# A two-layer decoder step: layer 1's sample products behind a piece of projection, the last unit's transposes in other banks, its residual rows loaded early

## The chip, the cores and the metric

One NeuronCore of one Trainium2 chip. The metric is the device time of one launch in microseconds (us). TensorE (PE, with its weight loads PEld), VectorE (DVE), ScalarE (ACT), GpSimd (POOL) and the DMA-issuing SyncE (SP) each work through a queue of their own, in order, and wait on semaphores.

## What is computed

One inference step of a trunk of two layers, in fp32, for a prompt of 16 meta tokens and 1024 tokens and for 8 samples of one token each, with the same weights. Layer 0 mixes by gated linear attention, layer 1 by Mamba-2 SSD. The part that matters here is layer 1:

```python
proj = (h @ w_in)                                    # z, x|B|C, dt
xbc = silu(conv(xbc)); dt = softplus(dt_raw + dt_bias)
# per chunk, per group:
y = einsum(cb, lmat * dt, x) + einsum(Cm, S) * exp(acum)
S = exp(a_last) * S + einsum(Bm, w, x)
y = (y + d_skip * x) * silu(z)                       # then RMS norm by group
out = y @ w_out
x = x + rmsnorm(out) * post_norm
```

For the samples S is an input (8 samples, 32 heads of 64 x 128), and the new S an output. The outputs are both y, and all new states.

## The kernel before

The 1048 columns (24 of samples and meta tokens, then 8 steps of 128 tokens) form two groups G: steps 0 to 4 and 5 to 8. Layer 1's 32 heads form four units u of eight heads. The run goes through (L, G, u). While one unit is scanned, PE does the projections of the next; in (1, 1, 3) none are left. A projection piece is 24 matmuls, in four parts of six (L1265); every weight tile comes by DMA, is split by ACT into a high part (L735, L742) and by DVE into a low part (L749, L751).

`Plan.skeleton` writes one list of tasks in order; `("fill", x)` stands for the next parts of projection. `program` walks this list once for each engine, and each engine emits its share of a task, so the list is the order within every queue, and semaphores are all there is between queues. `ev(u, s)` numbers the events (unit, step).

For an event the list has, among others: `decay` (ACT, L2049 to L2061), `scan` (PE L2213, L2216, L2223; DVE L2234 to L2256, of which L2248 is the skip product d_skip * x), `gates` (PE L2265 transposes z), `norm` (DVE L2272 multiplies by z), `inputs` of the next event, `products` of the event before (PE L720, 24 matmuls; DVE L1892 adds them to y_acc), `turn` (PE L2289 transposes y; ACT L2298 makes yt_hi, DVE L2304 yt_lo) and `square` (ACT L2281; POOL L2029, L2032). PSUM bank SU holds the new state's increment (L2216), the transposed z and the transposed y, one after the other, so `banks_free` and `pe_gates` wait for its readers. The three banks of the projections lie idle in the last unit.

Step 0 of a unit in group 0 holds the samples: for each of eight, PE transposes the old state into SU (L2161), ACT copies it to `s_ys` (L2179) and scales the old state (L2181), PE multiplies the copy with C (L2167, the answer), and DVE adds x times B to the state (L2192). POOL stores the new state (L2012) and then loads the state of the sample three further on (L2002) into a ring of four.

The last step of a layer, for a step s: `r_square` (ACT L868 twice, POOL L874 to L880), `r_in` loads the old x into `x_rows` (SP L833, two buffers, so it waits for the store of two rows before), `r_add` (DVE L898, L903), `r_out` stores (SP L845).

```python
pe.wait_ge(self.ss_copied, i + 1)
pe.matmul(self.Y[1][0:n, :], t["cm"][:, b * C0:(b + 1) * C0], t["y"][:, :], start=(b == 0),
```

Of the kernel before, what the change touches and what calls it, by code (L numbers as in the profile page):

```python
# [103 lines left out]
class Plan:  # L104
# [72 lines left out]
    def skeleton(self):  # L177
# [3 lines left out]
        def stage(L, name, e, first_only=False):  # L181
            if 0 <= e < len(EVENTS):
                u, s = EVENTS[e]
                if name.startswith("r_"):
                    if u == U - 1:
                        tasks.append((name, L, s))
                elif name == "load":
                    k = UNITS.index((L, group_of(s), u))
                    if s == GROUP_STEPS[group_of(s)][0]:
                        tasks.append(("mark", k))  # L190
                    tasks.append(("load", L, u, s))
                else:
                    tasks.append((name, L, u, s))
# [30 lines left out]
        for L, steps in enumerate((gla, ssd)):  # L224
            for e, (u, s) in enumerate(EVENTS):
# [136 lines left out]
def hybrid_kernel(nc, x_prompt, x_sample, state_gla, state_ssm, state_conv, meta_tokens, pre_norm,  # L362
# [16 lines left out]
    with ExitStack() as top:  # L379
# [6 lines left out]
        m = {}  # L386
        m["h"] = sb("h", [P, 2, KT, GROUP_LEN[0]], F32R)
# [31 lines left out]
        with nc.cleanup_on_exit():  # L419
# [9 lines left out]
            rows.added_to, rows.old_turned = (gla.added, ssd.added), pieces.old_turned  # L429
            layers = (gla, ssd)  # L430
# [4 lines left out]
def program(block, plan, W, rows, gates, sizes, consts, pieces, layers):  # L435
# [143 lines left out]
    def _(pe):  # L579
        consts.wait_made(pe)  # L580
        for task in order:
# [19 lines left out]
            elif name == "sample":  # L601
                layers[at[0]].pe_sample(pe, *at[1:])
            elif name == "turn":
# [151 lines left out]
class Rows:  # L755
# [27 lines left out]

    def weight_run(self, sp, kind, L, G):
# [32 lines left out]
    def load_residual(self, sp, L, s):  # L817
# [4 lines left out]
        if j >= 2:  # L822
# [9 lines left out]
        for p0, src in copies:  # L832
            sp.dma_start(self.m["rows"][p0:p0 + src.shape[0], j % 2, :], src).then_inc(self.r_in[j % 2], 16)  # L833

    def store(self, sp, L, s):
# [9 lines left out]
        sp.dma_start(dst, self.m["rows"][0:n, j % 2, :]).then_inc(out[s % 2], 16)  # L845
# [11 lines left out]
    def square(self, act, job):  # L857
# [4 lines left out]
        else:  # L862
            act.wait_ge(self.added_to[L], 2 * (ev(U - 1, s) + 1))
        for half in range(2):
            before = self.squares[job] - 2 + half
# [28 lines left out]
    def add(self, dve, L, s):  # L894
# [7 lines left out]
        x = self.m["rows"][0:n, j % 2, :]  # L902
# [230 lines left out]
class Pieces:  # L1133
# [69 lines left out]
    def wait_unit_stored(self, sp, k):  # L1203

        last = max(q for i, q in self.stage.items() if i <= self.plan.last[k])
        for r in range(RING):
            sp.wait_ge(self.stored[r], 16 * ((last - r) // RING + 1))

# [686 lines left out]
class Ssd:  # L1895
# [249 lines left out]
    def pe_sample(self, pe, u, b):  # L2145
        t, n, i, e = self.t, C0, NS * u + b, ev(u, 0)
# [19 lines left out]
        pe.wait_ge(self.ss_copied, i + 1)  # L2166
# [60 lines left out]
    def dve_scan(self, dve, u, s):  # L2227
        t, m, e, n = self.t, self.m, ev(u, s), step_cols(s)[1]
        hs = slice(HPG * u, HPG * u + HPG)
        S, y, xw, heads = self.S[:, u % 2, :], t["y"], t["xw"], self.split_heads  # L2230
        dve.wait_ge(self.el_done, e + 1)
# [13 lines left out]
        if e:  # L2245
            dve.wait_ge(self.y_turned, e)
            dve.wait_ge(self.rows.squared, self.rows.squares[("square", 1, *EVENTS[e - 1])])
        dve.tensor_tensor(heads(y[0:n, :]), heads(self.X[0:n, :]), self.by_head(m["dskip"][0:n, hs], n),  # L2248
                          ALU.mult).then_inc(self.skipped, 1)
# [9 lines left out]

    def pe_gates(self, pe, u, s):  # L2260
        e, n = ev(u, s), step_cols(s)[1]
        pe.wait_ge(self.z_in[e % 2], 16 * (e // 2 + 1))
        pe.wait_ge(self.s_new, e + 1)
        for j in range(4):
            last = pe.transpose(self.SU[0:n, j * P:(j + 1) * P], self.t["zc"][:, e % 2, j, 0:n], self.m["ident"][:, :])  # L2265
        last.then_inc(self.z_turned, 1)

    def dve_gate(self, dve, u, s):
# [3 lines left out]
        dve.tensor_tensor(y[0:n, :], y[0:n, :], self.SU[0:n, :], ALU.mult).then_inc(self.gated, 1)  # L2272
# [11 lines left out]
    def pe_turn(self, pe, u, s):  # L2284
        e, n = ev(u, s), step_cols(s)[1]
        pe.wait_ge(self.gated, e + 1)
        pe.wait_ge(self.s_new, e + 1)
        for j in range(4):
            last = pe.transpose(self.SU[:, j * n:(j + 1) * n], self.t["y"][0:n, j * P:(j + 1) * P],  # L2289
# [3 lines left out]
    def act_turn(self, act, u, s):  # L2293
# [4 lines left out]
        act.activation(self.t["ythi"][:, :, 0:n], self.SU[:, 0:4 * n].rearrange("p (a c) -> p a c", a=4),  # L2298
                       ACT.Copy).then_inc(self.yt_hi, 1)

    def dve_turn(self, dve, u, s):
        t, e, n = self.t, ev(u, s), step_cols(s)[1]
        dve.wait_ge(self.yt_hi, e + 1)
        dve.tensor_tensor(t["ytlo"][:, :, 0:n], self.SU[:, 0:4 * n].rearrange("p (a c) -> p a c", a=4),  # L2304
# [83 lines left out]
```

## Time and profile before

| | |
|---|---|
| median of 3 runs | 1702.47 us (1698.49 to 1703.93) |
| the profiled execution's own time | 1701.42 us |
| its span, first to last instruction | 1699.6 us |
| mean granted TensorE clock | 0.975 |
| busy PE / DVE / ACT / POOL | 1558.4 / 1199.1 / 843.0 / 230.3 us |

A row of the timeline gives the start in us, the duration in us, engine, line, operation, output and inputs, xcount; in brackets the engine's idle time before it and what ended that. A row of waits gives who waited for whom: us in total, times, longest. A row of windows gives for a stretch its length, then busy us and count of PE, PEld, DVE, ACT and POOL, the granted PE clock, the share of the DMA engines and GB/s.

### The profile page before, as it was taken

The page shows a single profiled execution, that of the slowest core. Times are in us where ns is not written, and L with a number is a line of the kernel's source. Part 1 is how long each engine was busy: PE and PEld are TensorE (multiplying, and loading weights), DVE is VectorE, ACT ScalarE, POOL GpSimd, SP SyncE. Part 2 cuts the span into 40 slices and gives each one's busy share as a digit, 9 for nine tenths or more (in the row PEclk, how much of TensorE's full clock was granted, in tenths as well). Part 3 has the DMA queues.
Part 4 walks back from the last instruction along what each step waited for, and adds up shares of the span by engine and source line. Part 5 has one row for each costly group of instructions (what it writes and reads, how often), then busy time and mean ns, then how long its engine had stood idle before and what let it go on. Part 6 is the DMA issues. An engine that isn't in the chain of part 4 may idle for free. (4 is left out here: it accounts for less than half of the span.)

```text
span 1699.6 us, 26206 instructions
## 1 busy us (share of the span) xinstructions
PE 1558.4 (92%) x9082; PEld 1273.8 (75%) x9082; DVE 1199.1 (71%) x2387; ACT 843.0 (50%) x1867; POOL 230.3 (14%) x412
## 2 busy tenths in 40 slices
PE   6999999899999888987899998999899999999875
PEld 5879787667878777885797787677477778877754
DVE  4455577767877978867676677675677878587675
ACT  4634343346456454436555544554545545455451
POOL 4010112011212100112001101200201200000012
PEclk8999999999999999998999998999999999999998
DMA  5553446245565413556645664662465766665652
GB/s 166 148 154 108 134 134 169 63 118 153 177 196 167 128 47 98 159 157 188 168 104 147 165 168 116 193 144 68 144 175 142 204 174 153 164 159 135 165 127 81
DMA packets 313530, 244.79 MB, mean 144 GB/s; under 512 B 32772, under 2 KB 283464, under 8 KB 313368
## 3 DMA queue, kind: packets, MB, share of 16 engines
q1 hardware_dynamic: 305400, 216.90, 47.1%
q0 software_dynamic: 8000, 26.22, 4.9%
q8 instruction: 74, 1.21, 0.3%
q14 instruction: 56, 0.46, 0.1%
HBM read 182.59 MB, written 60.68 MB: 143 GB/s over the span
## 5 line engine op out<-in xcount | busy, mean ns | idle before, releaser
L1265 PE MATMUL bank<-h,w 128*128 128x268 f32 (+1 forms) x4752 | 842.2, 331 | 24.6 <-ACT w L735 20.3
L1265 PEld LDWEIGHTS bank<-h,w 128*128 128x128 f32 x4752 | 702.3, 192 | 128.4 <-issue 60.5
L720 PE MATMUL bank<-s_w_out,s_yt_hi 128*128 128x512 f32 (+1 forms) x576 | 182.7, 398 | 9.3 <-DVE s_w_out L751 4.5
L749 DVE TENSOR_TENSOR w<-w_raw,w 128x1024 fp32r<-128x1024 f32 x132 | 161.0, 1220 | 39.9 <-ACT w L735 39.5
L735 ACT ACTIVATE w<-w_raw 128x1024 fp32r<-128x1024 f32 x132 | 138.8, 1051 | 25.7 <-DMA w_raw<-in_ssd_w_in_dram 25.3
L720 PEld LDWEIGHTS bank<-s_w_out,s_yt_hi 128*128 128x128 f32 (+1 forms) x576 | 101.2, 180 | 38.4 <-DVE s_w_out L751 5.9
L1356 DVE SCALAR_TENSOR_TENSOR conv<-before_conv,cw,conv 128x260 f32<-128x260 f32 (+2 forms) x216 | 125.1, 579 | 6.8
L720 PE MATMUL bank<-s_w_out,s_yt_lo 128*128 128x512 f32 (+1 forms) x288 | 113.9, 395 | 0.0
L2029 POOL TENSOR_SCALAR s_ymean<-s_ysum 128x1 f32<-128x1 f32 (+1 forms) x36 | 16.8, 465 | 678.1 <-ACT squares L2281 678.1
L720 PE MATMUL bank<-g_w_out,g_ot_hi 128*128 128x512 f32 (+1 forms) x288 | 101.1, 433 | 1.9 <-DVE g_ot_lo L1845 1.9
L2054 ACT ACTIVATE s_decay<-s_decay,t_ac 128x128 f32<-128x128 f32 (+1 forms) x288 | 85.4, 379 | 1.2
L1726 DVE COPY_PREDICATED g_attn<-g_lmask,bank 128x128 f32<-128x128 int32 (+1 forms) x208 | 60.8, 292 | 32.3 <-PE bank L1708 24.2
L2223 PEld LDWEIGHTS bank<-s_xdt,s_decay 128*128 128x128 f32 (+1 forms) x576 | 67.5, 185 | 18.9 <-issue 18.9
L1311 ACT ACTIVATE conv<-bank,cw 128x268 f32<-128x268 f32 (+1 forms) x72 | 45.8, 636 | 69.9 <-PE bank L1265 61.5
L1568 POOL TENSOR_SCALAR g_omean<-g_osum 128x1 f32<-128x1 f32 (+1 forms) x36 | 16.6, 460 | 438.2 <-ACT squares L1820 438.2
L2298 ACT ACTIVATE s_yt_hi<-bank 128x512 fp32r<-128x512 f32 (+1 forms) x36 | 20.1, 558 | 107.5 <-PE bank L2289 107.4
L1396 DVE SCALAR_TENSOR_TENSOR stage<-stage,conv 128x268 f32<-128x268 f32 (+1 forms) x72 | 37.3, 518 | 44.9 <-ACT stage L1373 44.6
L720 PEld LDWEIGHTS bank<-g_w_out,g_ot_hi 128*128 128x128 f32 (+1 forms) x288 | 53.5, 188 | 19.8 <-DVE g_ot_lo L1845 3.4
L2223 PE MATMUL bank<-s_xdt,s_decay 128*128 128x64 f32 (+1 forms) x576 | 66.5, 269 | 0.0
L751 DVE SCALAR_TENSOR_TENSOR s_w_out<-w_raw,wn,s_w_out 128x1024 fp32r<-128x1024 f32 x32 | 41.0, 1282 | 35.1 <-ACT s_w_out L742 35.1
L742 ACT ACTIVATE s_w_out<-w_raw,wn 128x1024 fp32r<-128x1024 f32 x32 | 36.7, 1146 | 57.5 <-DMA w_raw<-in_ssd_w_out_dram 30.1
L1658 ACT ACTIVATE g_vr_turned<-bank 128x512 f32<-128x512 f32 (+1 forms) x36 | 21.3, 592 | 87.4 <-PE bank L1646 87.4
(214 smaller groups left out, 2557.0 us busy)
## 6 DMA issues: line engine op xcount, KB each, us to landing
w_raw<-in_ssd_w_in_dram SPq DMA_DIRECT2D x80, 512.0 KB, 4.2
w_raw<-in_gla_w_in_dram SPq DMA_DIRECT2D x48, 512.0 KB, 4.3
s_decay<-kept_acd SPq DMA_DIRECT2D x32, 512.0 KB, 8.4
w_raw<-in_ssd_w_out_dram SPq DMA_DIRECT2D x32, 512.0 KB, 4.2
g_chunk<-kept_gq SPq DMA_DIRECT2D x32, 448.0 KB, 4.9
s_chunk<-kept_sq SPq DMA_DIRECT2D x32, 384.0 KB, 4.8
kept_sq<-stage SPq DMA_DIRECT2D x80, 134.0 KB, 4.3
kept_sq<-stage SPq DMA_DIRECT2D x40, 256.0 KB, 5.1
```

Source lines behind the costliest of these rows:

```text
L720: last = pe.matmul(bank[0:n, :], yt[a][:, k, 0:n], wo[:, k, b, 512 * half:512 * half + 512], start=(k + a + b == 0), stop=(k == tiles - 1 ...
L735: act.activation(self.part(i, 0), self.raw(i), ACT.Copy).then_inc(self.w_hi, 1)
L742: act.activation(self.part(i, 0), self.raw(i), ACT.Copy, scale=self.norm_column(w)).then_inc(self.w_hi, 1)
L749: dve.tensor_tensor(self.part(i, 1), self.raw(i), hi, ALU.subtract).then_inc(self.w_lo, 1)
L751: dve.scalar_tensor_tensor(out=self.part(i, 1), in0=self.raw(i), scalar=self.norm_column(w), in1=hi, op0=ALU.mult, op1=ALU.subtract).then_ ...
L1265: last = pe.matmul(bank[:, 0:n], w[:, p.tile % 2, a, k, :], h[:, b, k, c:c + n], start=(i == 0), stop=(i == len(terms) - 1))
L1311: act.activation(self.work(i)[:, 0:n], bank[:, 0:n], ACT.Identity, scale=m["cw"][:, 3, a:a + 1], bias=m["cw"][:, 4, a:a + 1])
L1356: ins = dve.scalar_tensor_tensor(out=u[:, off:n], in0=x[:, k:k + w], scalar=cw[:, k, a:a + 1], in1=u[:, off:n], op0=ALU.mult, op1=ALU.add)
L1396: dve.scalar_tensor_tensor(out=self.slot(i)[:, 0:n], in0=self.slot(i)[:, 0:n], scalar=1.0, in1=self.work(i)[:, 0:n], op0=ALU.add, op1=ALU. ...
L1726: dve.copy_predicated(g[:, :], mk[:, li, :].bitcast(I32), self.L[li // 4][0:n, (li % 4) * P:(li % 4) * P + n]).then_inc(self.attn_part, 1)
L2054: last = act.activation(L[0:n, r, :], L[0:n, r, :], ACT.Relu, scale=-1.0, bias=ac[0:n, s, h:h + 1])
L2223: last = pe.matmul(self.Y[0][0:n, r * HD:(r + 1) * HD], G[0:n, r, :], t["xdt"][0:n, r * HD:(r + 1) * HD], start=True, stop=True)
```

## The change

Four edits. (1) `pe_sample` is cut in two: the transposes, and `pe_answer` with the product, which the list has behind the fill that followed the sample. (2) In the last unit z is transposed into the first and y into the second projection bank; `banks_free` no longer waits for yt_lo of an event of that unit, `pe_gates` not for the new state; and DVE does the skip product ahead of the state's two instructions. (3) The residual rows of steps 5 to 8 of layer 1 get four buffers in the room of `h`, which is free after the last projection, and all four loads stand behind the load of step 7's chunk. (4) `r_square` waits for each half of y_acc apart.

```diff
@@ skeleton
-                    if u == U - 1:
+                    if u == U - 1 and not (name == "r_in" and L == 1 and s in GROUP_STEPS[1]):
                         tasks.append((name, L, s))
...
                     tasks.append(("load", L, u, s))
+                    if (L, u, s) == (1, U - 1, GROUP_STEPS[1][2]):
+                        tasks.extend(("r_in", L, q) for q in GROUP_STEPS[1])
...
                                 tasks.append(("sample", L, u, i))
                                 tasks.append(("fill", at[0]))
+                                if L == 1:
+                                    tasks.append(("answer", u, i))
@@ hybrid_kernel
+            m["last_rows"] = holder(ctx, "")("last_rows", [P, len(GROUP_STEPS[1]), D])
         m["h"] = sb("h", [P, 2, KT, GROUP_LEN[0]], F32R)
@@ Rows
+        if (L, group_of(s)) == (1, 1):
+            self.h_free(sp)
+        elif j >= 2:
...
         for half in range(2):
+            if kind == "r":
+                act.wait_ge(self.added_to[L], 2 * ev(U - 1, s) + half + 1)
@@ Ssd
-        pe.wait_ge(self.ss_copied, i + 1)
+
+    def pe_answer(self, pe, u, b):
+        t, n = self.t, C0
+        pe.wait_ge(self.ss_copied, NS * u + b + 1)
         pe.matmul(self.Y[1][0:n, :], t["cm"][:, b * C0:(b + 1) * C0], t["y"][:, :], start=(b == 0),
...
-            pe.wait_ge(self.yt_lo, e)
+            if not self.last_unit(*EVENTS[e - 1]):
+                pe.wait_ge(self.yt_lo, e)
...
+        if self.last_unit(u, s):
+            skip()
         dve.wait_ge(self.el_done, e + 1)
...
-        pe.wait_ge(self.s_new, e + 1)
+        if self.last_unit(u, s):
+            self.pieces.all_free(pe)
+            pe.wait_ge(self.gated, e)
+        else:
+            pe.wait_ge(self.s_new, e + 1)
...
+        if self.last_unit(u, s):
+            self.pieces.all_free(pe)
+            pe.wait_ge(self.yt_lo, e)
+        else:
+            pe.wait_ge(self.s_new, e + 1)
```

The order of PE at the samples of unit 0 of layer 1, before (L2161 turns a state, L2167 is the answer, L1265 projects):

```order
L2161 MATMUL bank<-ident,s_sample_state 128x128 x4
L2167 MATMUL bank<-s_ys,s_c_masked 24x512
L1265 MATMUL bank<-h,w 128x268 x12
L2161 MATMUL bank<-ident,s_sample_state 128x128 x4
L2167 MATMUL bank<-s_ys,s_c_masked 24x512
```

And with the change, where these three have the lines 2186, 2195 and 1290:

```order
L2186 MATMUL bank<-ident,s_sample_state 128x128 x4
L1290 MATMUL bank<-h,w 128x268 x12
L2195 MATMUL bank<-s_ys,s_c_masked 24x512
L2186 MATMUL bank<-ident,s_sample_state 128x128 x4
L1290 MATMUL bank<-h,w 128x268 x12
```

The answer has moved behind twelve matmuls of projection; in other samples these are six.

The end of SP's queue before, from the last w_out tiles on:

```order
L705 DMA w_raw<-in_ssd_w_out_dram 128x1024 x2
L1962 DMA s_chunk<-kept_sq 128x6x128
L1964 DMA s_decay<-kept_acd 128x8x128
L1968 DMA s_z<-kept_sq 128x4x128
L833 DMA x_rows<-kept_x 128x1024 x2
L845 DMA out_dram<-x_rows 128x1024
L833 DMA x_rows<-kept_x 128x1024
```

And with the change, with the chunk of step 7 ahead:

```order
L1987 DMA s_chunk<-kept_sq 128x6x128
L1989 DMA s_decay<-kept_acd 128x8x128
L1993 DMA s_z<-kept_sq 128x4x128
L850 DMA last_rows<-kept_x 128x1024 x4
L714 DMA w_raw<-in_ssd_w_out_dram 128x1024 x2
```

The four rows have moved ahead of the last two w_out tiles; behind them stand the chunk of step 8 and the four stores.

## Rows read from the trace of the kernel before

**Rows 1.** The page: busy us, share of the span and count.
```profile
PE 1558.4 (92%) x9082; PEld 1273.8 (75%) x9082; DVE 1199.1 (71%) x2387; ACT 843.0 (50%) x1867; POOL 230.3 (14%) x412
```

**Rows 2.** Waits of PE, whole span.
```profile
PE bank L2167 <- ACT s_ys L2179: 29.0, 32, 6.1
PE bank L1265 <- ACT w L735: 20.3, 11, 4.8
```

**Rows 3.** Waits of PE in 755:806, 900:952, 1040:1092, 1185:1235 (units 0 to 3).
```profile
PE bank L2167 <- ACT s_ys L2179: 10.5, 8, 6.1
PE bank L2167 <- ACT s_ys L2179: 5.1, 8, 0.8
PE bank L2167 <- ACT s_ys L2179: 5.4, 8, 0.9
PE bank L2167 <- ACT s_ys L2179: 8.0, 8, 3.6
```

**Rows 4.** Timeline of PE, unit 0, sample 3.
```profile
783.97 0.60 PE L2161 MATMUL bank<-ident,s_sample_state 128*128 128x128 f32 x4
...
785.25 1.04 PE L2167 MATMUL bank<-s_ys,s_c_masked 128*24 128x512 f32 x2 [0.69 <-ACT s_ys L2179]
...
786.22 1.74 PE L1265 MATMUL bank<-h,w 128*128 128x268 f32 x12
...
787.80 0.60 PE L2161 MATMUL bank<-ident,s_sample_state 128*128 128x128 f32 x4
```

**Rows 5.** Timeline, unit 0: sample 0's answer, the projection behind it, sample 3's load.
```profile
771.14 1.90 PE L2167 MATMUL bank<-s_ys,s_c_masked 128*24 128x512 f32 x2 [6.12 <-ACT s_ys L2179]
...
772.97 3.05 PE L1265 MATMUL bank<-h,w 128*128 128x268 f32 x12
...
778.75 0.75 POOL L2002 DMA_DIRECT2D s_sample_state<-in_state_ssm_dram  x1
```

**Rows 6.** Timeline of PE, unit 3, sample 2.
```profile
1202.84 1.35 PE L2167 MATMUL bank<-s_ys,s_c_masked 128*24 128x512 f32 x2 [3.56 <-ACT s_ys L2179]
...
1204.12 4.30 PE L1265 MATMUL bank<-h,w 128*128 128x512 f32 x12
```

**Rows 7.** DMA issues in 755:806 and 1040:1092 (KB, us to landing); timeline of unit 2.
```profile
s_sample_state<-in_state_ssm_dram POOLq DMA_DIRECT2D x8, 256.0 KB, 4.1
s_sample_state<-in_state_ssm_dram POOLq DMA_DIRECT2D x8, 256.0 KB, 3.7
...
1060.85 0.60 PE L2161 MATMUL bank<-ident,s_sample_state 128*128 128x128 f32 x4
...
1065.85 0.75 POOL L2002 DMA_DIRECT2D s_sample_state<-in_state_ssm_dram  x1
...
1071.13 0.60 PE L2161 MATMUL bank<-ident,s_sample_state 128*128 128x128 f32 x4
```

**Rows 8.** Last unit: timeline, windows, DMA issues of 1600:1700.
```profile
1634.23 2.48 SPq L705 DMA_DIRECT2D w_raw<-in_ssd_w_out_dram  x2
...
1645.47 0.74 PE L720 MATMUL bank<-s_w_out,s_yt_hi 128*128 128x512 f32 x2 [2.82 <-DVE s_w_out L751]
...
1624.00:1634.00 10.00, 7.62 (x41) 6.16 (x40) 7.52 (x11) 3.32 (x8) 0.00 (x0) 1.00 0.54 118
1670.00:1672.00 2.00, 1.44 (x5) 1.17 (x6) 1.10 (x2) 0.00 (x0) 0.00 (x0) 0.77 0.78 262
...
s_z<-kept_sq SPq DMA_DIRECT2D x4, 256.0 KB, 7.8
```

**Rows 9.** Timeline of PE, the scan of step 7 in the last unit.
```profile
1651.15 1.10 PE L2213 MATMUL bank<-states,s_chunk 128*128 128x512 f32 x2 [1.51 <-DVE s_yt_lo L2304]
```

**Rows 10.** Timeline of DVE and POOL at the end.
```profile
1663.97 1.28 DVE L898 SCALAR_TENSOR_TENSOR y_acc<-y_acc,stats,norm_weight 128x1024 f32<-128x1024 f32 x1
1664.02 1.27 POOL L2029 TENSOR_SCALAR s_ymean<-s_ysum 128x1 f32<-128x1 f32 x1 [10.01 <-ACT squares L2281]
...
1693.56 1.23 DVE L903 TENSOR_TENSOR x_rows<-x_rows,y_acc 128x1024 f32<-128x1024 f32 x1 [2.42 <-DMA x_rows<-kept_x]
```

More of the change, by code:

```diff
@@ L386, in hybrid_kernel @@
         m = {}
+        with ExitStack() as ctx:
+            m["last_rows"] = holder(ctx, "")("last_rows", [P, len(GROUP_STEPS[1]), D])
         m["h"] = sb("h", [P, 2, KT, GROUP_LEN[0]], F32R)
@@ L429, in hybrid_kernel @@
             rows.added_to, rows.old_turned = (gla.added, ssd.added), pieces.old_turned
+            rows.h_free = pieces.all_done
             layers = (gla, ssd)
@@ L602, in _ @@
                 layers[at[0]].pe_sample(pe, *at[1:])
+            elif name == "answer":
+                ssd.pe_answer(pe, *at)
             elif name == "turn":
@@ L782, in __init__, with place @@
                                                     "n_scaled", "r_scaled", "r_added"))
+    def place(self, j):
+        if j < 2 * STEPS - len(GROUP_STEPS[1]):
+            return self.m["rows"][:, j % 2, :]
+        return self.m["last_rows"][:, j - 2 * STEPS + len(GROUP_STEPS[1]), :]
     def weight_run(self, sp, kind, L, G):
@@ L832, in load_residual @@
         for p0, src in copies:
-            sp.dma_start(self.m["rows"][p0:p0 + src.shape[0], j % 2, :], src).then_inc(self.r_in[j % 2], 16)
+            sp.dma_start(self.place(j)[p0:p0 + src.shape[0], :], src).then_inc(self.r_in[j % 2], 16)
     def store(self, sp, L, s):
@@ L844, in store @@
             dst, out = d["yp"][0, P * (s - 1):P * s, :], self.y_out
-        sp.dma_start(dst, self.m["rows"][0:n, j % 2, :]).then_inc(out[s % 2], 16)
+        sp.dma_start(dst, self.place(j)[0:n, :]).then_inc(out[s % 2], 16)
     def all_stored(self, sp):
@@ L901, in add @@
         dve.wait_ge(self.r_in[j % 2], self.residual_in(j))
-        x = self.m["rows"][0:n, j % 2, :]
+        x = self.place(j)[0:n, :]
         dve.tensor_tensor(x, x, row[0:n, :], ALU.add).then_inc(self.r_added, 1)
@@ L1207, in wait_unit_stored, with all_done, all_free @@
             sp.wait_ge(self.stored[r], 16 * ((last - r) // RING + 1))
+    def all_done(self, engine):
+        engine.wait_ge(self.done, len(self.list))
+    def all_free(self, engine):
+        for i in range(len(self.list) - 3, len(self.list)):
+            self.wait_free(engine, i)
     def old_turned(self, engine):
@@ L2230, in dve_scan, with skip @@
         S, y, xw, heads = self.S[:, u % 2, :], t["y"], t["xw"], self.split_heads
+        def skip():
+            if e:
+                dve.wait_ge(self.y_turned, e)
+                dve.wait_ge(self.rows.squared, self.rows.squares[("square", 1, *EVENTS[e - 1])])
+            dve.tensor_tensor(heads(y[0:n, :]), heads(self.X[0:n, :]), self.by_head(m["dskip"][0:n, hs], n),
+                              ALU.mult).then_inc(self.skipped, 1)
+        if self.last_unit(u, s):
+            skip()
         dve.wait_ge(self.el_done, e + 1)
@@ L2244, in dve_scan @@
             dve.tensor_copy(S, self.SU[:, :]).then_inc(self.s_new, 1)
[L2245 to L2249, printed above, removed]
+        if not self.last_unit(u, s):
+            skip()
         from_state = self.mark(dve.tensor_tensor(heads(xw[0:n, :]), heads(self.Y[1][0:n, :]),
@@ L2256, in dve_scan, with last_unit, z_bank, y_bank @@
         dve.tensor_tensor(y[0:n, :], y[0:n, :], xw[0:n, :], ALU.add).then_inc(self.y_summed, 1)
+    def last_unit(self, u, s):
+        return (group_of(s), u) == (1, U - 1)
+    def z_bank(self, u, s):
+        return self.pieces.banks[0] if self.last_unit(u, s) else self.SU
+    def y_bank(self, u, s):
+        return self.pieces.banks[1] if self.last_unit(u, s) else self.SU
     def pe_gates(self, pe, u, s):
@@ L2286, in pe_turn @@
         pe.wait_ge(self.gated, e + 1)
-        pe.wait_ge(self.s_new, e + 1)
+        if self.last_unit(u, s):
[3 more added lines that the diff above has]
+            pe.wait_ge(self.s_new, e + 1)
         for j in range(4):
-            last = pe.transpose(self.SU[:, j * n:(j + 1) * n], self.t["y"][0:n, j * P:(j + 1) * P],
+            last = pe.transpose(self.y_bank(u, s)[:, j * n:(j + 1) * n], self.t["y"][0:n, j * P:(j + 1) * P],
                                 self.m["ident"][0:n, 0:n])
```

13 lines of the change are left out of this document (5 added, 8 removed).

## The prediction, before the run

> **What bounds the kernel now.** Read the page's busy line first: TensorE (PE) is busy 92% of a 1699.6 us span, the next engine 71% [rows 1]. So time is saved where PE waits, and nowhere else for certain. The table of waits names what PE waits for: the largest entry is L2167, the product of a sample's copied state with C, waiting for ScalarE's copy L2179, 29.0 us in 32 waits; next comes the projection waiting for converted weights, 20.3 us over the whole run [rows 2]. The 32 waits are the 32 samples of layer 1, eight in each of four units. Cut by unit they are 10.5, 5.1, 5.4 and 8.0 us [rows 3]. The timeline of one sample shows the form: four transposes of the state, 0.69 us idle while ScalarE copies it, the product, a piece of projection of 1.74 us, and the next transposes 3.83 us after the first [rows 4]. The projection waits for nothing there; it is merely behind the product in PE's queue.
>
> The last 75 us are another regime. After the last projection PE runs scan, gate, product and turn of the last unit with little beside them, and a chain through four engines sets the time. Its visible stalls are a w_out tile [rows 8], PE waiting for yt_lo before each scan [rows 9], and a residual row that arrives 2.42 us after VectorE wants it [rows 10].
>
> **Part 1, samples in two stages.** The product moves behind the piece of projection, so ScalarE's 0.6 us copy runs under 0.9 to 3 us of PE work. PE issues exactly as many instructions as before; no engine gets a new one. What can be won is each sample's wait, as far as the next limit allows. The copy is covered by the projection; if that piece had to wait, for a bank or a weight, the cover would be gone and the 0.69 us would come back. Next late are the sample's own loads: POOL issues the load of sample b+3 only after VectorE has finished sample b and the store of b-1 has landed.
>
> Unit 0. The first wait is 6.12 us, because ScalarE is held up by an earlier store; the projection that now goes first took 3.05 us. But the load of sample 3 was issued at 778.75 behind work of VectorE that does not get faster [rows 5]; with 4.1 us to landing [rows 7] sample 3 is turned no earlier than 782.85, where it was turned at 783.97 [rows 4]. That is 1.1 us; then four waits of 0.69 and sample 5's 0.24, which is shorter because two more products stand ahead of it: 3.0. Together **4.1**, of 7.4 if the load did not bind.
>
> Unit 1: all eight waits lie under their projections, 5.1 us [rows 3]; I leave 0.5 to loads: **4.6**.
>
> Unit 2 has more short pieces, so its samples come faster. From the transposes of sample 2 to those of sample 5 there are 10.28 us, about 8.2 without three waits of 0.7; the load of sample 5 is issued 5.0 us after sample 2 is turned, and lands 3.7 later, at 8.7 [rows 7]. So it is 0.5 us late, and so are its like; I take 1.5 off the 5.4: **3.9**. If every landing took 5 us instead, 2.9 would be lost.
>
> Unit 3: the wait of 3.56 us at sample 2 stands before a piece of 12 projections with 512 columns that took 4.30 us [rows 6]. It now runs under that wait, so the next transposes come 4.3 us earlier; the waits of the samples before it are inside that, since VectorE sets when ScalarE gets to that copy. Four waits of 0.69 and one of 0.24 more, less 0.8 for loads: **6.5**.
>
> Sum 19.1 us. The projections then run ahead of their weights by that much, and the weights' loads and conversions do not get faster; as an estimate I let 1.5 us, a fourteenth of today's 20.3 us of waits for weights [rows 2], come back. **Net -17.6**; bounds -8 (loads pace all four units) and -26.7 (29.0 less 3.1 of the first wait that the projection cannot cover, plus 0.8 for the piece in unit 3 that is longer than its wait).
>
> **Part 2, the last unit's turns in the projection banks.** Scan s no longer waits for yt_lo of s-1, nor the gates for the new state, and VectorE does the skip product first, while PE scans. Steps 6, 7 and 8 of the last unit are concerned. Step 7: PE waited 1.51 us [rows 9]. Now it waits for VectorE's second addition to y_acc, some 0.4 us after the turn, so the scan starts 1.1 us sooner, and VectorE has the skip behind it: **-1.1**. Step 6 is bound by a w_out tile [rows 8]: 0. Step 8: VectorE runs without a gap from yt_lo over the row addition of step 5 to the sum that PE waits for, and the skip only changes its place in that row: 0. For step 5 the event before belongs to unit 2, whose wait remains: 0. PE idles longer before step 8's products instead; the granted clock averaged 0.77 in 1670 to 1672 after such a pause [rows 8], so part of that stretch ran at 1.2 instead of 2.4 GHz, and it may last a little longer. I set 0, up to +1.7.
>
> **Part 3, the last residual rows in h's room.** All four loads are issued right behind the chunk of step 7, at some 1625.8, and none at the end. The end wins what L903 waited, 2.42 us [rows 10]: **-2.4**. Against it stands their place in SP's queue: they are ahead of the third w_out tile of unit 3, issued at 1634.23; PE waits for the fourth, behind it, until 1645.47 [rows 8]. In 1624 to 1634 the DMA engines are 54% busy, 5.4 us of work; a row of 512 KB takes a share of 0.78 of 2 us, 1.56 us [rows 8], so four take 6.2. The work then lasts from 1624.3 to 1635.9 at best, and 1.7 us are left when the tile is issued, 3.1 if gaps before 1625.8 stay unused. I take **+2.0** for the tile, the w_out chain behind it and the end; bounds 0 and +5. The Trainium skill says (DMA: Bandwidth & Descriptors, "Queues, rings and completion order") that on each engine the descriptors of one queue's ring are consumed in order. By that rule the tile waits for all four rows, at the upper of the two figures, +3.1; the 7.8 us that the small z chunk takes behind the decay chunk agree [rows 8]. Where the tile could overtake, the term would be 0.
>
> **Part 4, squares by halves.** The last step's first square is off the end of ScalarE's queue, 0.76 us sooner. But the next to use it is POOL, and a one-column operation of POOL took 1.27 us at 1664.02, to the end of VectorE's L898, which had begun at 1663.97 [rows 10]. At the end L898 and L903 of step 7 run at that very time. So POOL mostly waits for VectorE anyway: **-0.2**, bounds 0 and -0.8. The Trainium skill (SBUF — State Buffer, "SBUF: two separate sides") calls the port pair that VectorE and GpSimd share an exclusive lock for the whole instruction; by it the gain is the 0.2, without it 0.8.
>
> Sum of the tail: -1.1 - 2.4 + 2.0 - 0.2 = **-1.7**. Whole: -17.6 - 1.7 = **-19.3 us**. The profiled execution took 1701.42, the median of the runs is 1.05 above it; 1701.4 - 19.3 = 1682.
>
> **The rivals.**
> *All waits vanish.* Loads arrive in time and no weight is late: -26.7 - 1.7, **1673 us**. For it: no wait for a load is among the large waits of PE before [rows 2]. Against it: the issue times [rows 5, 7].
> *The sample loads take over as the pace.* With faster samples stores and loads crowd, a load lands in 5.5 us instead of 4, and three samples take 5.0 + 5.5 us [rows 7], 3.5 each against 3.83 [rows 4]; in units 1 and 2 little is left. Gains of 3, 1.3, 1.3 and 4 us, less 1.5, the tail as above: **1692 us**. It shows as PE idle before L2161 behind a load.
> *It does not do what it says.* ScalarE's copy gets later by what PE gains, since its queue also holds the evacuations: the wait moves onto L1265 or stays at L2167, only the end gains: **1699 us**. Against it: a wait of 0.69 us [rows 4] is little more than the copy itself, so ScalarE was not behind.
> *The early rows block the w_out tile.* One mechanism, in SP's queue at 1626 to 1660. If the four rows, 2.1 MB, move strictly first and at the 118 GB/s of that stretch [rows 8], they take 17.8 us from 1625.8, and the tile lands some 8 us later than it did. That is not yet a loss: part 1 and the rest of the tail win 21.3. It decides from the point where the tile is 21.3 us late, that is rows at 67 GB/s; at 57 GB/s it is 26.5 late, **1707 us**. Against it: one row moved at 262 GB/s [rows 8].
>
> **How the numbers follow.** Forecast 1682 with its own 1677 to 1688: 0.55. All waits vanish: 0.20. Loads as pace: 0.18. No change: 0.04. Blocked tile: 0.03. A measurement of this kernel can tell about 0.3%, 5.1 us, from no change. Faster takes the first three cases but for the worst of the third, 0.91; same 0.06, slower 0.03. The range reaches from the full gain less 2 to the load-bound case plus 1: 1671 to 1693.
>
> **What would show it.** Right: the waits at L2167 for L2179 fall from 29.0 to under 6, the sample stages end some 4, 9, 13 and 19 us sooner in turn, PE's busy time stays; L903 of the last row follows L898 at once; the w_out tile is converted some 2 us later after its predecessor. Wrong: long waits at L2161 on loads, at L1265 on weights in 750 to 1240, or PE idle for more than 4 us longer before the last unit's first products.

## The result and the profile after

| | before | changed |
|---|---|---|
| median, 5 runs each (us) | 1702.47 | 1693.79 (1690.34 to 1695.51) |
| ratio, 95% interval | | 0.995, 0.993 to 0.9971 |
| the profiled execution's span (us) | 1699.6 | 1692.7 |
| its mean granted TensorE clock | 0.975 | 0.969 |

The kernel is faster by 8.7 us, 0.5%, and the interval leaves out 1. The forecast was 1682, and its range ended at 1693: the direction and most mechanisms held, the size did not. First the page's busy line, which answers to [rows 1].

```profile
PE 1565.2 (92%) x9082; PEld 1280.5 (76%) x9082; DVE 1200.0 (71%) x2387; ACT 842.1 (50%) x1867; POOL 230.2 (14%) x412
```

PE issues as many instructions as before, and yet is busy for 6.8 us longer: part of the instructions ran at the lower clock. Its waits, to be read beside [rows 2]:

```profile
PE bank L1290 <- ACT w L744: 20.4, 11, 4.6
...
PE bank L2186 <- DMA s_sample_state<-in_state_ssm_dram: 9.2, 7, 2.8
...
PE bank L2195 <- ACT s_ys L2207: 6.1, 3, 2.8
```

The 29.0 us behind the copies are down to 6.1, as part 1 meant. In their place stand 9.2 us at the transposes for the samples' loads, a wait that the page of before does not have. The wait for weights has not moved (20.3, now 20.4).

To see where the time went, cut both executions at instructions that both have: the 42 projections ahead of layer 1's first samples (747.30 before, 750.27 after), the transposes of z (L2265, now L2315) in step 1 of each unit and in step 5 of the last unit, which is its first, and PE's end. The table gives the length of each stretch before, and for the changed kernel and those of the experiments the difference to it, in us.

| stretch | before | changed | e1 | e2 | e5 | e9 | e10 | e11 | e12 |
|---|---|---|---|---|---|---|---|---|---|
| up to layer 1's samples | 747.3 | +3.0 | +3.4 | -3.2 | +0.6 | -0.4 | -1.3 | -0.7 | +1.8 |
| samples of unit 0 | 82.3 | -2.6 | -4.7 | -1.3 | -5.7 | -0.3 | -6.7 | -6.2 | -6.0 |
| of unit 1 | 138.0 | -4.1 | -4.6 | -0.4 | -6.5 | +0.3 | -7.1 | -7.2 | -6.3 |
| of unit 2 | 142.2 | -1.0 | -2.7 | -2.5 | -7.0 | -4.3 | -7.3 | -8.4 | -7.4 |
| of unit 3 | 151.9 | -3.9 | -1.1 | +5.0 | -4.2 | +1.3 | -4.5 | -4.1 | -3.5 |
| four units together | | -11.6 | -13.2 | +0.8 | -23.3 | -3.0 | -25.6 | -26.0 | -23.2 |
| to step 5 of the last unit | 362.4 | +0.1 | +0.1 | +3.8 | +0.1 | -0.1 | -0.2 | -0.7 | -0.4 |
| to PE's end | 61.5 | +4.3 | -0.1 | +4.2 | +5.4 | +4.0 | -0.4 | -3.1 | -0.3 |
| to the end | 14.1 | -2.7 | -0.2 | -2.7 | -2.7 | -2.7 | -2.7 | -2.7 | -0.4 |

The first stretch is the same program in all of them; that it varies by 6.6 us is noise of single executions. A unit's stretch has noise too: e2, whose samples run as before, differs from before by -2.5 to +5.0 in one unit and by +0.8 in the four together, and e9, where the copies set the pace as before, by -4.3 to +1.3 and by -3.0. The stretch up to step 5 of the last unit, with no edit in it that could cost so much, has +3.8 in e2. So a unit's own figure is rough, and the sum of the four is good to some 3 us. The changed kernel's -6.9 in this execution is 3.0 of noise, -11.6 from the samples, +4.3 up to PE's end and -2.7 behind it.

**Why the samples won 11.6 and not 19.** Unit 1, the life of one of the four buffers: transposes of sample 1, POOL's store of it, POOL's load of sample 5 into the same buffer, transposes of sample 5; between them the transposes and the store of sample 2 (timeline).

```profile
916.48 0.66 PE L2186 MATMUL bank<-ident,s_sample_state 128*128 128x128 f32 x4
...
919.51 0.66 PE L2186 MATMUL bank<-ident,s_sample_state 128*128 128x128 f32 x4
...
920.48 0.76 POOL L2037 DMA_DIRECT2D out_dram<-s_sample_state  x1 [1.39 <-DVE s_sample_state L2220]
...
923.52 0.76 POOL L2037 DMA_DIRECT2D out_dram<-s_sample_state  x1 [1.54 <-DVE s_sample_state L2220]
...
924.26 0.75 POOL L2027 DMA_DIRECT2D s_sample_state<-in_state_ssm_dram  x1
...
930.01 0.66 PE L2186 MATMUL bank<-ident,s_sample_state 128*128 128x128 f32 x4 [1.55 <-DMA s_sample_state<-in_state_ssm_dram]
```

4.0 us go by until the store, 3.8 until the load is issued, 5.75 until it has landed: 13.5 us a turn, with four buffers 3.4 us a sample. The 3.8 us are not the landing of the store of sample 1, for POOL does not stand idle ahead of the load: it stands behind the store of sample 2, which waited for VectorE's update of that sample. So it is with all seven loads that PE waited for: none of them had waited for a store to land. Four buffers let POOL fetch three samples ahead, and three samples take 10.5 us, from the transposes of sample 2 over its update and the load of sample 5 to the transposes of sample 5 (919.51 to 930.01), 3.5 us each. Where nothing holds PE, it needs 2.4 to 3.0 in this stage (913.49, 916.48, 919.51, 921.92 are the first four transposes). So the ring of buffers had become the pace. And a pause can cost twice. In unit 0, sample 3 waits 2.79 us for its load; the granted clock is then 0.50, that is 1.2 GHz, for six microseconds (timeline and windows of unit 0; before, the same piece took 1.74 us [rows 4]):

```profile
780.55 0.75 POOL L2027 DMA_DIRECT2D s_sample_state<-in_state_ssm_dram  x1
...
784.42 1.11 PE L2186 MATMUL bank<-ident,s_sample_state 128*128 128x128 f32 x4 [2.79 <-DMA s_sample_state<-in_state_ssm_dram]
...
785.19 3.03 PE L1290 MATMUL bank<-h,w 128*128 128x268 f32 x12
...
788.15 1.90 PE L2195 MATMUL bank<-s_ys,s_c_masked 128*24 128x512 f32 x2
```
```profile
778.00:783.00 5.00, 3.63 (x20) 2.04 (x18) 4.86 (x15) 3.17 (x8) 2.38 (x4) 1.00 0.72 192
784.00:790.00 6.00, 5.58 (x19) 3.66 (x19) 3.61 (x13) 2.88 (x9) 2.61 (x4) 0.50 0.90 252
```

**The last unit.** Timeline of steps 6 and 7, to be read beside [rows 8, 9]: the four rows ahead of the tiles, the tiles, ScalarE's conversion of the third, PE's three pauses within one group of products, and the next scan.

```profile
1617.35 5.14 SPq L850 DMA_DIRECT2D last_rows<-kept_x  x4
...
1625.65 2.46 SPq L714 DMA_DIRECT2D w_raw<-in_ssd_w_out_dram  x2
...
1631.77 0.71 PE L729 MATMUL bank<-s_w_out,s_yt_hi 128*128 128x512 f32 x2 [2.35 <-issue]
...
1631.86 1.15 ACT L751 ACTIVATE s_w_out<-w_raw,wn 128x1024 fp32r<-128x1024 f32 x1 [5.43 <-DMA w_raw<-in_ssd_w_out_dram]
...
1634.39 0.73 PE L729 MATMUL bank<-s_w_out,s_yt_hi 128*128 128x512 f32 x2 [0.99 <-DVE s_w_out L760]
...
1639.44 1.22 PE L729 MATMUL bank<-s_w_out,s_yt_hi 128*128 128x512 f32 x2 [4.09 <-DVE s_w_out L760]
...
1645.94 1.12 PE L2242 MATMUL bank<-states,s_chunk 128*128 128x512 f32 x2 [0.41 <-DVE y_acc L1917]
```

From the tile's issue to its conversion 6.2 us pass; before they were 3.66, from 1634.23 [rows 8] to

```profile
1637.89 1.15 ACT L742 ACTIVATE s_w_out<-w_raw,wn 128x1024 fp32r<-128x1024 f32 x1 [2.87 <-DMA w_raw<-in_ssd_w_out_dram]
```

so the rows cost 2.55. The 15 products from 1639.44 then took 5.66 us where before they took 3.74, and the 24 from 1665.31 took 8.38 for 7.35, both behind a pause of PE and with the clock down (windows):

```profile
1638.00:1643.00 5.00, 3.56 (x8) 2.81 (x9) 4.81 (x7) 0.23 (x2) 0.00 (x0) 0.50 0.02 3
1665.00:1670.00 5.00, 4.69 (x11) 3.75 (x12) 0.85 (x2) 0.00 (x0) 0.00 (x0) 0.50 0.00 0
```

With the 1.10 that the scan of step 7 wins (0.41 for 1.51 us of wait) that makes 2.55 + 1.92 + 1.03 - 1.10 = 4.4, the 4.3 of the table. The end, beside [rows 10], is as forecast: the last sum follows at once.

```profile
1685.35 1.28 DVE L915 SCALAR_TENSOR_TENSOR y_acc<-y_acc,stats,norm_weight 128x1024 f32<-128x1024 f32 x1 [0.80 <-POOL stats L897]
1686.67 1.22 DVE L920 TENSOR_TENSOR last_rows<-last_rows,y_acc 128x1024 f32<-128x1024 f32 x1
```

### The profile page after: what moved, and what is told of

Its sections match the earlier page's. It is cut to its first block and busy times, and to the rows that moved or that the text cites. A ratio compares the mean times of both kernels' runs of the same rounds, so it can differ in the third digit from the quotient of the medians.

```text
span 1692.7 us, 26229 instructions
## 1 busy us (share of the span) xinstructions
PE 1565.2 (92%) x9082; PEld 1280.5 (76%) x9082; DVE 1200.0 (71%) x2387; ACT 842.1 (50%) x1867; POOL 230.2 (14%) x412
## 5 line engine op out<-in xcount | busy, mean ns | idle before, releaser
L1290 PE MATMUL bank<-h,w 128*128 128x268 f32 (+1 forms) x4752 | 845.9, 332 | 24.5 <-ACT w L744 20.4
L2054 POOL TENSOR_SCALAR s_ymean<-s_ysum 128x1 f32<-128x1 f32 (+1 forms) x36 | 17.6, 489 | 680.1 <-ACT squares L2331 680.1
L1917 DVE SCALAR_TENSOR_TENSOR y_acc<-bank,s_yrstd,y_acc 128x512 f32<-128x512 f32 (+1 forms) x54 | 39.8, 746 | 34.8 <-PE bank L729 34.7
```

Of the source, the lines that this page charges most:

```text
L1290: last = pe.matmul(bank[:, 0:n], w[:, p.tile % 2, a, k, :], h[:, b, k, c:c + n], start=(i == 0), stop=(i == len(terms) - 1))
L1917: return dve.scalar_tensor_tensor(out=y, in0=bank, scalar=rstd, in1=y, op0=ALU.mult, op1=ALU.add)
```

## The experiments

Twelve kernels, each timed in five rounds against the kernel before on the same chip. In those built on the changed kernel, e2 to e11, the loads of the four rows signal on spare semaphores, one each; nothing else is added to what the diffs show. The signals cost nothing that shows: behind step 5 of the last unit e2 takes +4.2 and -2.7, the changed kernel +4.3 and -2.7. The runs were made on three chips, e1 to e4, e5 to e8 and e9 to e12; between these groups the ratios are the better measure, since before itself has a median of 1703.5 on two of the chips and 1699.8 on the third.

| run | median (us) | before beside it | ratio, 95% interval |
|---|---|---|---|
| e1 part 1 alone | 1690.6 | 1703.5 | 0.992, 0.9906 to 0.9934 |
| e2 parts 2 to 4 alone | 1703.7 | 1703.5 | 0.9997, 0.9982 to 1.0011 |
| e3 rows late | 1690.65 | 1703.5 | 0.9919, 0.9903 to 0.9936 |
| e4 loads first | 1703.0 | 1703.5 | 0.9997, 0.9984 to 1.0009 |
| e5 six buffers | 1679.8 | 1703.5 | 0.9873, 0.9848 to 0.9897 |
| e6 rows late, filled pauses (misplaced) | 1692.5 | 1703.5 | 0.9943, 0.9925 to 0.996 |
| e7 e5 and e6 together | 1685.05 | 1703.5 | 0.99, 0.9871 to 0.9928 |
| e8 rows early | 1687.05 | 1703.5 | 0.991, 0.9887 to 0.9933 |
| e9 six buffers, no part 1 | 1703.0 | 1699.8 | 1.0021, 1.0008 to 1.0034 |
| e10 six buffers, rows early | 1675.5 | 1699.8 | 0.9852, 0.9832 to 0.9872 |
| e11 e10 and filled pauses | 1668.8 | 1699.8 | 0.9817, 0.9797 to 0.9838 |
| e12 six buffers, part 1 alone | 1678.2 | 1699.8 | 0.9866, 0.9847 to 0.9885 |

### Which part carries the gain: e1 and e2

e1, on the kernel before (with `pe_answer` as in the change):

```diff
                                 tasks.append(("fill", at[0]))
+                                if L == 1:
+                                    tasks.append(("answer", u, i))
```

> The kernel before with part 1 alone: the answer behind the fill, nothing else changed. Theory A (loads, late copies and the clock behind these waits hold part 1 to what the trace of the changed kernel shows stage by stage, 2.5 to 3 + 3.9 + 2.1 + 5.2 us, less some 2 given back in unit 2): 9 to 13 us less than before, 1690 to 1693 us, PE waiting at the transposes for sample loads some 9 us in all. Theory B (part 1 wins the forecast 17.6 and parts 2 to 4 lose the difference): 1685. Theory C (part 1 wins little, the end carries the gain): 1699 or more.

e2, on the changed kernel:

```diff
                                 tasks.append(("sample", L, u, i))
-                                tasks.append(("fill", at[0]))
                                 if L == 1:
                                     tasks.append(("answer", u, i))
+                                tasks.append(("fill", at[0]))
```

> The changed kernel with part 1 undone: the answer ahead of the fill again, parts 2 to 4 kept, each of the four rows with a semaphore of its own. Theory A: the end loses a little, since the third w_out tile lands 2.5 us later and PE then runs its products at the lower clock: 1702 to 1705 us, and from the first product of step 5 to the end some 1.5 us more than before. Theory B (the end wins the forecast 1.7): 1700.5 or less. Theory C (parts 2 to 4 carry the gain): 1694.

Both came out by theory A. Part 1 alone gives 0.992, the whole change 0.995, parts 2 to 4 nothing (0.9997): their +4.2 up to PE's end and -2.7 behind it are 1.5 us of loss in the table. Beside part 1 they cost 0.3% by the two ratios, some 5 us, with intervals that overlap; the table shows 1.6 of that behind step 5. In e1 PE waits for sample loads as in the changed kernel:

```profile
PE bank L2165 <- DMA s_sample_state<-in_state_ssm_dram: 10.7, 8, 2.7
```

### What holds the samples: e4, e5, e9

e4, in `pool_sample`:

```diff
+        if i + SAMPLES - 1 < NS * U:
+            self.load_sample(pool, i + SAMPLES - 1)
         pool.wait_ge(self.ss_new, i + 1)
...
-        if i + SAMPLES - 1 < NS * U:
-            self.load_sample(pool, i + SAMPLES - 1)
```

> The changed kernel with POOL's load of sample b+3 ahead of its wait for VectorE's update of sample b and of the store of b, so that it waits only for the store of b-1. Theory A (sample 3's load of each unit is late because it stands behind the update of sample 0; later ones are late because transfers take 5.7 to 6 us): the wait of 2.8 us in unit 0 goes, with the slow stretch behind it, 2.5 to 4 us less, 1690 to 1691; the waits of sample 5 and later stay. Theory B (every load is late for POOL's order): the 9.2 us of waits at the transposes all go, 1686. Theory C (the wait moves on to the copies): 1694.

A miss of all three theories, though the wait of sample 3 in unit 0 did go: the whole gain of the samples was gone. POOL in unit 1 shows why (timeline).

```profile
928.30 0.75 POOL L2033 DMA_DIRECT2D s_sample_state<-in_state_ssm_dram  x1 [2.67 <-DMA out_dram<-s_sample_state]
929.04 0.76 POOL L2045 DMA_DIRECT2D out_dram<-s_sample_state  x1
934.14 0.75 POOL L2033 DMA_DIRECT2D s_sample_state<-in_state_ssm_dram  x1 [4.34 <-DMA out_dram<-s_sample_state]
934.88 0.76 POOL L2045 DMA_DIRECT2D out_dram<-s_sample_state  x1
```

The load waits for the store ahead of it to land, and the next store now stands behind that load: one store at a time, 5.8 us from store to store here, and 17.4 us of waits at the transposes. In this order the landing of the stores holds the loads; in the changed kernel it was the update ahead of them. Neither order issues the loads early enough with four buffers.

e5 gives the ring two more buffers (SSD_RING is 6), in room that is idle then:

```diff
+    def slot(self, i):
+        r = i % SSD_RING
+        if r < SAMPLES:
+            return self.t["ss"][:, r, :, :]
+        return self.m["rows"][:, 1, 512 * (r - SAMPLES):512 * (r - SAMPLES) + 512].rearrange(
+            "p (a n) -> p a n", a=4)
...
-        if i + SAMPLES - 1 < NS * U:
-            self.load_sample(pool, i + SAMPLES - 1)
+        if i + SSD_RING - 1 < NS * U:
+            self.load_sample(pool, i + SSD_RING - 1)
```

> The changed kernel with six buffers for layer 1's sample states instead of four (the fifth and sixth lie in the half of x_rows that is idle between the store of layer 0's step 7 and the load of layer 1's step 0), so that the load of sample b+5 is issued after the store of b, two samples sooner. Theory A (the waits at the transposes come from four buffers: a load needs the store of b-1 landed, and then 4 to 6 us): the 9.2 us of waits at the transposes fall under 2, and most of it is won, 1686 to 1689 us. Theory B (the transfers' share of the DMA engines sets the pace, not the number of buffers): less than 2 us won, 1692 or more. Theory C (the time moves to the waits for the copies, 6.1 us, since ScalarE and VectorE are late then): those rise to 10 or more, 1691.

Theory A in that the buffers were the cause, and more than it expected: 1679.8 us, 14 less than the changed kernel (ratio 0.9873 for 0.995). Its clause on the store of b-1 is not what the changed kernel's rows show above. The transposes (L2213 here) no longer wait for anything; in the view of that line the list of what PE sat idle for is empty:

```profile
L2213 PE MATMUL bank<-ident,s_sample_state x88: 272/273/476, 764.4 to 1203.5; 128*128 128x128 f32 x88
L2213 PE MATMUL bank<-ident,x_rows x40: 272/273/329, 784.3 to 1195.7; 128*128 128x128 f32 x40
its engine sat idle before it (us, times) until:
who waited for it (us, times):
```

The four units win 23.3 us (25.6 and 26.0 in e10 and e11), twice what they win with four buffers. That is more than theory B allows, and the transfers themselves got no faster (median 4.7 us to landing in 775 to 1250, where the changed kernel has 3.8); the waits for the copies stayed at 6.9 us, which is against theory C. Whether a queue of their own for the loads would do the same with four buffers was not tried. e9 is e5 with the edit of e2 on top.

> The changed kernel with six sample buffers and with part 1 undone; it fills the last corner of a square: four buffers without part 1 gave 1703.7 us, four with it 1693.8, six with it 1679.8. Theory A (without part 1 the copies set the pace and the loads arrive in time, so the buffers win only where part 1 has made the samples faster): within 3 us of 1703.7. Theory B (buffers and part 1 are separate gains, 14 us each way): 1690.

Theory A. Six buffers without part 1 win nothing (1.0021); the copies pace the samples as before, PE waiting

```profile
PE bank L2222 <- ACT s_ys L2234: 29.1, 32, 6.3
```

So part 1 is worth 0.9950 / 0.9997, about 8 us, with four buffers and 0.9873 / 1.0021, about 25 us, with six. Without parts 2 to 4 it is 13 with four (e1). No single edit gives the 25: six buffers alone win nothing.

### What the early rows cost: e3 and e8

The four loads stand behind the chunk of another step, step 8 in e3 (below) and step 6 (index 1) in e8:

```diff
-                    if (L, u, s) == (1, U - 1, GROUP_STEPS[1][2]):
+                    if (L, u, s) == (1, U - 1, GROUP_STEPS[1][3]):
```

> The changed kernel with the four residual rows issued behind the chunk of step 8, and so behind the last two w_out tiles. Theory A (the rows delay the tile by 2.5 us, and the longer pause costs 1.9 us more by the clock): the tile is converted 3.7 to 4.2 us after its predecessor's conversion frees the buffer instead of 6.2, the clock stays up in the products of step 5, 4.4 us less: 1689 to 1690 us, with nothing lost at the last row. Theory B (only the transfer counts, the clock falls anyway): 2.5 less, 1691. Theory C (the tile is bound by ScalarE's own queue, not by the rows): no change, 1694.

> The changed kernel with the four rows issued behind the chunk of step 6 instead of step 7, some 12 us sooner, so that they have landed before the chunk of step 7 and the third w_out tile are asked for. Theory A (the tile is late because 2.1 MB lie ahead of it at that moment): as good as behind the chunk of step 8, the tile converted some 3.7 us after its issue, 1690 to 1691 us. Theory B (the rows cost wherever they are, as traffic): 1693 to 1694.

By the medians both win back 3 us or more (1690.65 and 1687.05 against 1693.79), but their intervals overlap that of the changed kernel (0.9919 and 0.991 for 0.995). The traces decide it: the tile is converted 3.7 us after its issue in both, as in the kernel before; so the rows were what delayed it. In e8 (timeline):

```profile
1623.33 2.48 SPq L714 DMA_DIRECT2D w_raw<-in_ssd_w_out_dram  x2
...
1627.04 1.15 ACT L751 ACTIVATE s_w_out<-w_raw,wn 128x1024 fp32r<-128x1024 f32 x1 [2.92 <-DMA w_raw<-in_ssd_w_out_dram]
```

e3 came out by theory B: only the transfer was won. The clock did not stay up, it was down at once behind the pause of 2.35 us ahead of these products; in the changed kernel the same pause had left it up (1631.77 above).

```profile
1629.00:1634.00 5.00, 4.18 (x9) 2.81 (x9) 2.24 (x3) 4.50 (x11) 0.00 (x0) 0.50 0.93 173
```

The last stretch up to PE's end is 2.0 us longer than before in e3, 0.2 shorter in e8. That the rows are better early than late is not shown by the medians, whose intervals overlap.

### Whether the pauses bring the clock down: e6, e7, e10, e11

e6, on e3, and e7, with the buffers of e5:

```diff
         for k in range(tiles):
+            if last_unit and half == 0:
+                self.keep_busy(pe, {(5, 0): 18, (5, 3): 22, (8, 0): 26}.get((s, k), 0))
...
+    def keep_busy(self, pe, count):
+        for x in range(count):
+            pe.transpose(self.m["banks"][2][:, P * (x % 4):P * (x % 4) + P], self.m["ident"][:, :], self.m["ident"][:, :])
```

> The kernel with the rows behind the chunk of step 8, and in the last unit transposes of the identity into the third projection bank, which nobody reads, where PE is idle: 18 ahead of the products of step 5, 22 ahead of their last tile, 26 ahead of the products of step 8. Theory A (the clock falls because of these pauses): the stretches at 1.2 GHz from 1628.9 and 1659.6 go, 15 products in 3.7 us instead of 5.7 and 24 in 5.8 instead of 8.4; the last unit is 2 to 4 us shorter, 1687 to 1688 us. Theory B (the clock falls for another reason): stretches at 1.2 GHz stay and the transposes only cost, up to 1 us more: 1691 to 1692.

> The changed kernel with the three edits of the runs beside it together: six sample buffers, the rows behind the chunk of step 8, and the transposes of the identity in the pauses of the last unit. Theory A (loads, tile and clock are separate costs): 4.5 for the buffers, 3 for the rows, 3 for the clock, 1682 to 1685 us. Theory B (what is won in the samples comes back as waits for weights or as a lower clock elsewhere): 1688 or more.

Inconclusive by a mistake in the edit. The groups of 18 and 26 stand behind the wait that makes the pause, and the 26 at the products of step 8 instead of step 7; there they are only work. Up to PE's end e6 is 5.7 us longer than before and e7 5.2, where e3 is 2.0. Only the 22 stand in a pause, and PE's timeline of e6 shows the difference: 18 transposes at the low clock behind a wait, and further on the 22 ahead of one, with the products behind them at full speed, 15 in 3.7 us.

```profile
1626.90 4.07 PE L724 MATMUL bank<-ident 128*128 128x128 f32 x18 [2.40 <-DVE s_ys L2306]
...
1633.74 2.56 PE L724 MATMUL bank<-ident 128*128 128x128 f32 x22
1636.06 0.71 PE L737 MATMUL bank<-s_w_out,s_yt_hi 128*128 128x512 f32 x2
```

e10 puts the buffers of e5 and the rows of e8 together; e11 adds the transposes, now ahead of the waits:

```diff
     def pe_products(self, pe, u, s):
         e = ev(u, s)
+        if self.last_unit(u, s):
+            self.W.keep_busy(pe, {5: 18, 7: 26}.get(s, 0))
         pe.wait_ge(self.yt_lo, e + 1)
...
         for k in range(tiles):
+            if (L, G, u, s, half, k) == (1, 1, U - 1, 5, 0, 3):
+                self.keep_busy(pe, 14)
```

> Six sample buffers, and the four rows behind the chunk of step 6, both on the changed kernel. Theory A (both edits' gains add, 14.0 for the buffers and 3 to 6.7 for the rows): 1673 to 1677 us, no wait for sample loads over 2 us in all, the third w_out tile converted 3.7 us after its issue. Theory B (the rows' gain was noise of the clock): 1680.

> As the run beside it, with transposes of the identity into the third projection bank where PE pauses in the last unit, this time ahead of the waits: 18 ahead of the wait of the products of step 5, 14 ahead of the wait for their last tile, 26 ahead of the wait of the products of step 7. Nobody reads them. Theory A (the pauses let the clock fall): the granted clock stays at 1.00 from 1600 until PE has ended, the 24 products of step 7 take 5.8 us instead of 8.3, 2 to 4 us less than the run beside it. Theory B (the clock falls whatever PE does): no difference, or up to 1 us more.

Theory A in both. Windows of e10, then of e11, over the pauses of steps 6 and 8, the granted clock being the number behind POOL's:

```profile
1613.00:1623.00 10.00, 8.03 (x29) 6.04 (x29) 7.08 (x10) 4.54 (x11) 0.00 (x0) 0.83 0.51 96
1640.00:1651.00 11.00, 8.65 (x32) 7.01 (x32) 4.22 (x7) 0.18 (x1) 0.17 (x1) 0.69 0.04 17
```
```profile
1613.00:1623.00 10.00, 8.55 (x44) 6.73 (x45) 7.29 (x10) 4.53 (x10) 0.00 (x0) 1.00 0.43 85
1640.00:1651.00 11.00, 9.56 (x52) 7.81 (x51) 6.12 (x9) 2.79 (x8) 1.60 (x2) 1.00 0.00 1
```

In e10 the products of step 7 follow a pause of 3.30 us and take 8.0 us; in e11 the transposes fill the pause and they take 5.75. They start no sooner, 3.9 us after the transposes of z in both, since VectorE ends the wait:

```profile
1642.35 1.19 PE L731 MATMUL bank<-s_w_out,s_yt_hi 128*128 128x512 f32 x2 [3.30 <-DVE s_ys L2319]
```
```profile
1638.34 3.00 PE L726 MATMUL bank<-ident 128*128 128x128 f32 x26
1641.80 0.71 PE L738 MATMUL bank<-s_w_out,s_yt_hi 128*128 128x512 f32 x2 [0.46 <-DVE s_ys L2326]
```

By the traces that is 2.7 us up to PE's end (-3.1 against -0.4); the medians differ by 6.7, more than these 2.7, while the intervals of the two ratios overlap. The profiled execution of e10 is the fastest of its five (1671.1). What the rest is stays open.

### Parts 2 to 4 with six buffers: e12

The kernel before with the edits of e1 and e5.

> The kernel before with part 1 and six sample buffers, and none of parts 2 to 4. Theory A (parts 2 to 4 as they were made cost 1.5 us at the end): 1 to 3 us under the changed kernel with six buffers, 1677 to 1679 us, and 2 to 4 above the one with the early rows. Theory B (parts 2 to 4 win): 1681 or more.

1678.2, ratio 0.9866 against 0.9873 of e5: theory A in direction, though the intervals overlap, so the loss by parts 2 to 4 rests on the table (+2.7 in e5, -0.7 in e12 from step 5 of the last unit to the end). e11 beats all others, 0.9817, 31 us less than before.

## Why the prediction was wrong in size

**Part 1, the step that failed.** The term that was mis-sized is what the sample loads take off the gain. The forecast took off 3.3 us in unit 0, 0.5 in unit 1, 1.5 in unit 2 and 0.8 in unit 3, 6.1 in all, with landings of 3.7 to 4.1 us, the medians of eight loads [rows 7]. Measured were 9.2 us of waits for loads (2.8, 1.9, 3.2 and 1.3), and gains of 2.6, 4.1, 1.0 and 3.9 where 4.1, 4.6, 3.9 and 6.5 stood. Of the seven loads that PE waited for, four took 5.7 to 6.1 us to land. The faster samples did not make them so slow: the loads of the same four samples took 5.4 to 6.0 us before. The median hid them, and the forecast worked out unit 2 on the load of sample 5, which took 3.5. The row of sample 6 was in the trace: the load issued at 1068.88 landed some 6 us later (DMA issues of 1068.8:1069), 0.15 us ahead of the transposes that it is for.

```profile
1068.88 0.75 POOL L2002 DMA_DIRECT2D s_sample_state<-in_state_ssm_dram  x1
s_sample_state<-in_state_ssm_dram POOLq DMA_DIRECT2D x1, 256.0 KB, 6.0
1074.98 0.60 PE L2161 MATMUL bank<-ident,s_sample_state 128*128 128x128 f32 x4
```

Sample 7 had 0.05 us to spare. So unless their loads were issued sooner, a wait for a copy taken away ahead of these samples had to come back as a wait for a load. "If every landing took 5 us instead, 2.9 would be lost" in unit 2 was near the 3.2 us of waits there, but stood as an aside. "The sample loads take over as the pace" was a rival with a chance of 0.18 and 1692 us; its loop of three samples, 5.0 + 5.5 us, is what happened, with 4.75 + 5.75 at 919.51 to 930.01. Of the two conditions that the prediction named for a load, VectorE's update and the store of b-1, the update held all seven. e5 shows the rest of the working sound: with two more buffers the units win 23.3 to 26.0, close to "all waits vanish" (26.7).

**The first wait of unit 0** behaved as worked out: 2.8 us of the 6.12 stayed. But a long wait that stayed could also slow what came next, and the sum had no term for that in the samples. In unit 0 four waits for copies, 2.3 us, went between the transposes of sample 3 and those of sample 7, and no other wait came; yet that stretch took 15.27 us for 15.36, since the pieces behind the wait of 2.79 us ran at half the clock, 3.03 us for one of 1.74. That pauses do this is shown in the last unit (e11); in the samples it was seen, not tried.

**Weights.** The 1.5 us given back did not come: 20.4 us of waits for 20.3.

**Part 2.** Step 7 won its 1.1, and the products issued in step 8 start 7.87 us after the turn ends, as before: both as forecast. The lower clock there cost 1.03 of "up to +1.7", and was set at 0.

**Part 3.** The end won its 2.42. The tile came 2.55 us late where 2.0 stood, between the 1.7 and 3.1 that the prediction had worked out for a tile that waits for all four rows. The Trainium skill (DMA: Bandwidth & Descriptors, "Queues, rings and completion order") has descriptors consumed in the order of the ring, by which the tile waits for all four; the 2.55 us agree. What failed is "+2.0 for the tile, the w_out chain behind it and the end" as the whole price: the pause also cost 1.92 by the clock in the 15 products behind it, 4.5 together, just inside the bound of 5.

**Part 4.** From PE's end to the last row's L915 it takes 4.04 us for 4.32, -0.28 where -0.2 stood. POOL's one-column operation took 1.17 us beside VectorE's L920 and ended with it, at 1684.6, where before it took 0.19 us at 1688.91 beside no work of VectorE:

```profile
1683.33 1.23 DVE L920 TENSOR_TENSOR last_rows<-last_rows,y_acc 128x1024 f32<-128x1024 f32 x1
1683.43 1.17 POOL L894 TENSOR_SCALAR stats<-stats 128x1 f32<-128x1 f32 x1
```

The exclusive lock of the Trainium skill (SBUF — State Buffer, "SBUF: two separate sides") agrees with that.

In all, -17.6 for part 1 was -11.6, and -1.7 for the tail was +1.6. The other 3.0 us between the two profiled executions lie in the first 747 us, in code that did not change. Of the signs set down, the long waits at the transposes came, and PE's busy time did not stay. That the rival's 1692 lies so near to the median is partly luck: it had 8.1 us for part 1 where 11.6 were measured, and 1.7 won at the tail where 1.6 were lost.

## What to carry to other kernels

Before you price a wait that you take away from a loop, work out the period that the loop's ring of buffers allows: from the use of a sample over its update to the landing of the load that stands behind it, divided by the samples fetched ahead. Do it with the landing of each load and not with the median, and look how long before its use each one landed. If the period is close to the new pace, the ring is the next limit, and the edit and a deeper ring have to come together: here 8 us (13 without parts 2 to 4) and 0 apart, 25 together. Bulk loads that nobody waits for belong into a stretch in which the same queue has nothing urgent behind them. And a long pause of TensorE may have to be charged twice, once as idle time and once for the products behind it at half the clock.

## What was not expected of the hardware

Work that nobody needs can pay: 58 transposes of the identity, about 6.8 us of PE time in pauses, kept the granted clock at 1.00 in 1613 to 1623 and 1640 to 1651, where it had been 0.83 and 0.69. Not every pause brings the clock down: the one of 2.35 us ahead of the products of step 5 did in e3 and did not in the changed kernel, where it has the same length; one of 2.82 us in the kernel before did not either [rows 8], its 15 products took 3.74 us. What decides between them was not tried. And the same instructions over the first 747 us took from 3.2 us less to 3.4 us more in single executions: a few tenths of a per cent that belong to no edit, so a stretch should be compared from a mark at its own start.
